# Retention output with tokens on partitions and statistics by VectorE

### Which function is being tuned?

```python
    o, r_new = retention_chunkwise(q, k, v, r0)          # (B, T, H, 512)
    o = layer_norm(o, ret_gn_gain.reshape(N_RET_HEADS, RET_DV))
    o = o.reshape(B, T, RET_V).astype(x.dtype)
    y_ret = (jax.nn.silu(g_ret) * o) @ w_ret_out

def layer_norm(x, g, b=None):
    xc = xf - jnp.mean(xf, axis=-1, keepdims=True)
    y = xc * lax.rsqrt(jnp.mean(xc * xc, axis=-1, keepdims=True) + EPS) * g
```

### Which lines change?

The retention output is computed with tokens on partitions: three matmuls of 512 columns put the prompt's two blocks of 128 tokens into two banks, and the sample's output already lies so. All three go into the tile `osb`. VectorE's statistics instructions take mean and variance of each token, ScalarE makes the reciprocal root and scales and shifts in place, TensorE transposes back in twelve 128 x 128 transposes, and one VectorE instruction for each 128 values multiplies by gain and gate. The matmuls for mean and variance, the centring, the squares and the separate normalising go. The places of two queries and of the state updates shift by a few matmuls, and some semaphores, tiles and orders change with it (left out here as far as nothing below speaks of them).

```diff
-QUERY_AT = ((0, 6), (1, 3), (4, 3), (5, 3))
-UPDATE_AT = ((1, 0), (1, 2), (1, 4), (1, 6), (4, 4), (4, 6), (5, 4), (5, 6))
+QUERY_AT = ((1, 0), (1, 5), (4, 3), (5, 3))
+UPDATE_AT = ((1, 0), (1, 3), (1, 5), (1, 7), (4, 3), (4, 5), (5, 3), (5, 5))
-BACK_AT, MEAN_AT, VAR_AT = (5, 7), (6, 5), (7, 7)
+BACK_AT = ((7, 5), (7, 6), (7, 7), (8, 4))
...
 # TensorE, late_out
-                for i in range(2):
-                    e = 2 * p + i
-                    o = aux[(A_P + p) % 3]
-                    pe.matmul(o[:, i * SEQ:(i + 1) * SEQ], vtok[:, 0, e * P:(e + 1) * P], stm[:, 0:SEQ], start=True, stop=False)
-                    mm = pe.matmul(o[:, i * SEQ + P:(i + 1) * SEQ], vtok[:, 1, e * P:(e + 1) * P], stm[:, SEQ:SEQ + P],
-                                   start=False, stop=True)
+                o = aux[(A_P + p) % 3]
+                mm = pe.matmul(o[:, :], stm[:, p * P:(p + 1) * P], vtok[:, 0, :], start=True, stop=(p == 0))
+                if p == 1:
+                    mm = pe.matmul(o[:, :], stm[:, SEQ:SEQ + P], vtok[:, 1, :], start=False, stop=True)
...
-            def late_back(l, hd):
-                pe.wait_ge(stat_read, l * STATS + (hd + (ST_X + 1)))
-                for e in range(4):
-                    mm = pe.transpose(aux[A_XT % 3][:, e * P:(e + 1) * P], xo[:, e * P:(e + 1) * P], con[:, C_ID:C_ID + P])
+            def late_back(l, hd, e):
+                aux_free(H, pos)
+                pe.wait_ge(o_normed, H * 3 + 3)
+                o = aux[pos % 3]
+                for c in range(2):
+                    pe.transpose(o[:, c * P:(c + 1) * P], osb[:, c, e * P:(e + 1) * P], con[:, C_ID:C_ID + P])
+                tokens = con[:, C_ID:C_ID + P].rearrange("p (i g t) -> p g i t", i=4, g=4)
+                pe.transpose(o[:, SEQ:SEQ + P], osb[:, 2, e * P:(e + 1) * P], tokens).then_inc(aux_done, 1)
-            def late_mean(l, hd):
-                for e in range(4):
-                    mm = pe.matmul(aux[A_MEAN % 3][:, 0:T], ones_v[:, :], oT[:, e, :], start=(e == 0), stop=(e == 3))
-            def late_var(l, hd):
-                for e in range(4):
-                    mm = pe.matmul(aux[A_VAR % 3][:, 0:T], ones_v[:, :], sqo[:, e, :], start=(e == 0), stop=(e == 3))
...
 # ScalarE
+            def rsqrt_of_tokens(H, n, c, table):
+                if table:
+                    log_exp_table()
+                act.wait_ge(mv_done, H * 2 + (n + 1))
+                act.activation(rs3[:, c], mv[:, c, 1], ACT.Ln, bias=eps[:, 0:1]).then_inc(ln_done, 1)
+                act.wait_ge(ln_done, H * 2 + (n + 1))
+                act.activation(rs3[:, c], rs3[:, c], ACT.Exp, scale=-0.5).then_inc(rs_done, 1)
+            def normalise_tokens(H, n, chunks):
+                act.wait_ge(nm_done, H * 2 + (n + 1))
+                for c in chunks:
+                    act.activation(osb[:, c, :], osb[:, c, :], ACT.Identity, bias=nm3[:, c:c + 1], scale=rs3[:, c:c + 1]).then_inc(o_normed, 1)
 # in late(l, hd, j, table)
+                if j == 3:
+                    rsqrt_of_tokens(H, 0, slice(0, 2), True)
+                if j == 4:
+                    normalise_tokens(H, 0, range(0, 2))
                 if j == 5:
                     act.wait_ge(stat_done, l * STATS + (hd + (ST_X + 1)))
-                    act.activation(xo[:, :], X[:, :], ACT.Copy).then_inc(stat_read, 1)
...
+                    act.activation(osb[:, 2, :], X[:, :], ACT.Copy).then_inc(stat_read, 1)
+                if j == 6:
+                    rsqrt_of_tokens(H, 1, slice(2, 3), table)
                 if j == 7:
-                    act.wait_ge(dve_aux, H * AUX_DVE + 22)
-                    act.activation(sqo[:, :, :], oT[:, :, :], ACT.Square).then_inc(sq_done, 1)
-                if j == 8:
-                    act.wait_ge(aux_done, H * AUX_HEAD + (A_VAR + 1))
-                    rsqrt(l, aux[A_VAR % 3][:, 0:T], None, hd + RS_RET, aux_read=H * AUX_ACT + 9)
+                    normalise_tokens(H, 1, range(2, 3))
...
 # VectorE
-            def centre(l, hd):
...
-            def normalise(l, hd, last=False):
...
+            def token_stats(l, hd, n, chunks):
...
+                for c in chunks:
+                    dve.bn_stats(bn[:, c, :], osb[:, c, :]).then_inc(bn_done, 1)
+            def token_mean_var(chunks):
+                for c in chunks:
+                    mean_var = dve.bn_aggr(mv[:, c, :], bn[:, c, :])
+                mean_var.then_inc(mv_done, 1)
+            def token_shift(l, hd, n, c):
+                dve.wait_ge(rs_done, H * 2 + (n + 1))
+                dve.scalar_tensor_tensor(out=nm3[:, c], in0=mv[:, c, 0], scalar=-1.0, in1=rs3[:, c],
+                                         op0=ALU.mult, op1=ALU.mult).then_inc(nm_done, 1)
+            def taps_and_tokens(l, hd, j, n):
+                if j == 2 or j == 6:
+                    chunks = range(0, 2) if j == 2 else range(2, 3)
+                    token_stats(l, hd, j // 4, chunks)
+                    dve.wait_ge(bn_done, H * 3 + chunks[-1] + 1)
+                    conv_taps(l, n)
+                    token_mean_var(chunks)
+                else:
+                    if j == 3:
+                        token_shift(l, hd, 0, slice(0, 2))
+                    conv_taps(l, n)
+            def gated_output(l, hd, e):
+                dve.wait_ge(sg_ready, H * 4 + 4)
+                dve.wait_ge(aux_done, H * AUX_HEAD + (pos + 1))
+                dve.scalar_tensor_tensor(out=go[:, hd * 4 + e, :], in0=aux[pos % 3][:, 0:T], scalar=g_(G_RET + hd * 4 + e),
+                                         in1=sg[:, e, :], op0=ALU.mult, op1=ALU.mult).then_inc(dve_aux, 1)
 # in VectorE's head(l, hd, first), after the split and the updates of step j
-                    conv_taps(l, taps[j])
+                        taps_and_tokens(l, hd - 1, j, taps[j])
                     if j == 6 and not first:
-                        centre(l, hd - 1)
+                        token_shift(l, hd - 1, 1, slice(2, 3))
+                    if j >= 8 and not first:
+                        for e in ((0, 1, 2), (3,), (), ())[j - 8]:
+                            gated_output(l, hd - 1, e)
 # after the last head of a layer
                 dve.wait_ge(sample_conv_step, (l + 1) * SAMPLE_OPS)
-                normalise(l, last, True)
+                for e in range(3):
+                    gated_output(l, last, e)
...
+                gated_low(1)
+                gated_output(l, last, 3)
+                gated_low(2)
```

More of the change, by code:

```diff
@@ L49 @@
 SIGS, SIG_G, SIG_GB, SIG_GA, SIG_GATE = 62, 8, 24, 32, 40
-SQS, SQ_RET, SQ_CONV, SQ_POST, SQ_FFN, SQ_POST2 = 44, 8, 12, 20, 28, 36
+SQS, SQ_CONV, SQ_POST, SQ_FFN, SQ_POST2 = 40, 8, 16, 24, 32
 STATS, ST_X, ST_CMEAN, ST_CVAR, ST_POST, ST_FFN, ST_POST2 = 10, 1, 5, 6, 7, 8, 9
-RSTDS, RS_RET, RS_CONV, RS_POST, RS_FFN, RS_POST2 = 9, 1, 5, 6, 7, 8
-AUX_HEAD, AUX_ACT, AUX_DVE = 31, 9, 22
+RSTDS, RS_CONV, RS_POST, RS_FFN, RS_POST2 = 5, 1, 2, 3, 4
+AUX_HEAD, AUX_ACT, AUX_DVE = 32, 7, 25
 ROPES, CONVS, POSTS = 12, TAPS, 16
@@ L63 @@
 FFN_FIRST = 3
-A_KT, A_KTS, A_S, A_V, A_VS, A_P, A_U, A_PU, A_U2, A_XT, A_MEAN, A_VAR = 0, 1, 2, 3, 6, 8, 10, 18, 20, 28, 29, 30
+A_KT, A_KTS, A_S, A_V, A_VS, A_P, A_U, A_PU, A_U2, A_O = 0, 1, 2, 3, 6, 8, 10, 18, 20, 28
 READER = ([("dve", 0), ("dve", 1), ("dve", 2), ("act", 0), ("act", 1), ("act", 2), ("dve", 3), ("dve", 4), ("act", 3), ("act", 4)]
           + [("dve", 5 + i) for i in range(8)] + [("act", 5), ("act", 6)] + [("dve", 13 + i) for i in range(8)]
-          + [("act", 7), ("dve", 21), ("act", 8)])
-BEFORE = {0: 30, 1: 28, 2: 29}
+          + [("dve", 21 + i) for i in range(4)])
+BEFORE = {0: 30, 1: 31, 2: 29}
 QUADS, QUAD = 4, 4
-QUERY_AT = ((0, 6), (1, 3), (4, 3), (5, 3))
-UPDATE_AT = ((1, 0), (1, 2), (1, 4), (1, 6), (4, 4), (4, 6), (5, 4), (5, 6))
+QUERY_AT = ((1, 0), (1, 5), (4, 3), (5, 3))
+UPDATE_AT = ((1, 0), (1, 3), (1, 5), (1, 7), (4, 3), (4, 5), (5, 3), (5, 5))
 PROMPT_STATE_AT = ((2, 3), (3, 3))
-BACK_AT, MEAN_AT, VAR_AT = (5, 7), (6, 5), (7, 7)
+BACK_AT = ((7, 5), (7, 6), (7, 7), (8, 4))
 C_COS, C_SIN, C_MASK, C_KDEC, C_KS, C_KM, C_VS, C_VM, C_QDEC, C_CD, C_ID = 0, 320, 640, 2432, 2440, 2444, 2448, 2449, 2452, 2708, 2712
@@ L119, in program @@
         ones_d = sb("ones_d", P)
-        ones_v = sb("ones_v", P)
         eps = sb("eps", 1)
         qz = sb("qz", 2, DB, 2 * DS)
+        bn = sb("bn", 3, 6)
+        mv = sb("mv", 3, 2)
+        rs3, nm3 = sb("rs3", 3), sb("nm3", 3)
         sts = sb("sts", P)
@@ L149, in program @@
         vhs = sb("vhs", 2, DV, dtype=F32R, offset=tmp_at)
-        xo = sb("xo", DV)
         vtok = sb("vtok", 3, DV)
@@ L154, in program @@
         state = [sb(f"state{i}", QUAD, DV) for i in range(2)]
+        vdup_at = at[0]
+        vdup = sb("vdup", 4, 2, P)
+        cw = sb("cw", KT * (1 + TAPS), offset=vdup_at)
         sg_at = at[0]
         sg = sb("sg", 4, T)
-        oT_at = at[0]
-        oT = sb("oT", 4, T)
+        osb = sb("osb", 3, DV)
         past = sb("past", KT, DB, DS, offset=sg_at)
```

(141 more changed lines are left out.)

### What does the profiler show before the change?

How to read it: one execution, slowest core, us unless ns; L and a number is a source line. 1 busy time by engine, 2 the same in 40 slices (tenths; PEclk the granted TensorE clock), 3 DMA queues, 4 the chain that set the end, 5 groups by cost and what they waited for, 6 DMA issues and landing times.

```text
span 1625.4 us, 28225 instructions
## 1 busy us (share of the span) xinstructions
PE 1559.7 (96%) x10008; PEld 1433.0 (88%) x10008; DVE 1133.8 (70%) x1684; ACT 666.1 (41%) x973; POOL 285.8 (18%) x257
## 2 busy tenths in 40 slices
PE   6988999999999999999989999999999999999997
PEld 5987878786899999999979979687779998999997
DVE  6999887887767577654456988779786675555544
ACT  4323434353455353433343335253445544444433
POOL 6971100001110019910000400001020100000000
PEclk8999999999999999999999999999999999999999
DMA  6444846556344424444435555647364442444443
GB/s 258 143 170 143 292 149 241 194 209 238 124 143 149 171 92 155 153 144 156 156 116 165 199 185 219 220 170 281 136 219 156 149 137 79 160 151 143 154 156 114
DMA packets 64562, 275.69 MB, mean 170 GB/s; under 512 B 7232, under 2 KB 7232, under 8 KB 55232
## 3 DMA queue, kind: packets, MB, share of 16 engines
q1 hardware_dynamic: 52560, 192.17, 34.7%
q0 software_dynamic: 11888, 82.04, 14.0%
HBM read 230.30 MB, written 43.89 MB: 169 GB/s over the span
## 4 chain that ended last, share of the span: by engine, by line
PE 77%; DVE 10%; issue 6%; DMA 4%; ACT 2%; DVEq 0%; POOL 0%; ACTq 0%
PE bank L414 22%; PE bank L416 21%; PE bank L415 21%; DMA rs_out<-state 3%; DVE wlo L1032 2%; DVE acc L1067 2%; PE bank L551 2%; DMA state<-r_in 2%; PE bank L448 1%; PE bank L586 1%; PE bank L568 1%; DVE state L1098 1%; PE bank L534 1%; PE bank L503 1%; DVE x L1336 1%
## 5 line engine op out<-in xcount | busy, mean ns | idle before, releaser
L414 PE MATMUL bank<-hhi,whi 128*128 128x320 f32 x2016 | 656.7, 326 | 11.8 <-DVE wlo L1032 9.2
L1032 DVE TENSOR_TENSOR wlo<-wring,whi 128x1024 fp32r<-128x1024 f32 x363 | 475.0, 1312 | 257.0 <-ACT whi L769 203.0
L416 PE MATMUL bank<-hhi,wlo 128*128 128x320 f32 x2016 | 624.8, 310 | 0.0
L415 PE MATMUL bank<-hlo,whi 128*128 128x320 f32 x2016 | 624.5, 310 | 0.0
L414 PEld LDWEIGHTS bank<-hhi,whi 128*128 128x128 f32 x2016 | 380.1, 189 | 73.1 <-issue 58.3
L415 PEld LDWEIGHTS bank<-hlo,whi 128*128 128x128 f32 x2016 | 380.7, 189 | 6.5 <-issue 3.8
L416 PEld LDWEIGHTS bank<-hhi,wlo 128*128 128x128 f32 x2016 | 380.1, 189 | 0.0
L769 ACT ACTIVATE whi<-wring 128x1024 fp32r<-128x1024 f32 x264 | 277.5, 1055 | 236.9 <-PE bank L416 236.5
L1067 DVE SCALAR_TENSOR_TENSOR acc<-up,par,acc 128x256 f32<-128x256 f32 x480 | 230.0, 544 | 0.0
L795 ACT ACTIVATE whi<-wring 128x1024 fp32r<-128x1024 f32 x96 | 101.4, 1056 | 99.6 <-PE bank L416 99.6
L799 ACT ACTIVATE sig<-bank 128x320 f32<-128x320 f32 x92 | 40.3, 438 | 209.0 <-PE bank L416 195.5
(11 more groups left out here) (155 smaller groups left out, 2012.2 us busy)
## 6 DMA issues: line engine op xcount, KB each, us to landing
wring<-w SPq DMA_DIRECT2D x364, 512.0 KB, 3.3
state<-r_in POOLq DMA_DIRECT2D x32, 1024.0 KB, 7.0
rs_out<-state POOLq DMA_DIRECT2D x32, 1024.0 KB, 5.4
rp_out<-pst POOLq DMA_DIRECT2D x8, 512.0 KB, 7.6
us<-c_in POOLq DMA_DIRECT2D x2, 1216.0 KB, 5.8
cs_out<-us POOLq DMA_DIRECT2D x2, 1216.0 KB, 8.2
cp_out<-up POOLq DMA_DIRECT2D x2, 1144.0 KB, 4.6
con<-consts POOLq DMA_DIRECT2D x1, 1420.0 KB, 9.7
```

What stands on the lines that cost most here:

```text
L414: pe.matmul(bank[g][:, 0:T], whi[j][:, k, :], hi, start=start and k == 0, stop=False)
L415: pe.matmul(bank[g][:, 0:T], whi[j][:, k, :], lo, start=False, stop=False)
L416: mm = pe.matmul(bank[g][:, 0:T], wlo[j][:, k, :], hi, start=False, stop=stop and k == n - 1)
L1032: return dve.tensor_tensor(dst, value, hi.bitcast(F32), ALU.subtract)
```

### How long did it take before?

| | |
|---|---|
| time, median of 3 runs | 1622.85 us (1619.75 to 1623.2) |
| the profiled execution, own time and span | 1627.17 us, span 1625.4 us |
| busy: TensorE matmul | 1559.7 us, 96% |
| busy: TensorE weight load (overlaps) | 1433.0 us, 88% |
| busy: VectorE | 1133.8 us, 70% |
| busy: ScalarE | 666.1 us, 41% |
| busy: GpSimd | 285.8 us, 18% |
| chain that ended last: TensorE, VectorE, issue, DMA, ScalarE | 77%, 10%, 6%, 4%, 2% |
| mean granted TensorE clock | 0.989 |

### What was expected?

The prediction took TensorE to set the time in the heads' stretch: 27 us saved, less 16 us of new wait, plus 5 us from updates' waits, gives 16 us less, 1607 us, range 1592 to 1621.

### What happened to the run time?

Run time went up by 3.3%.

The changed kernel took 1679.08 us (1674.83 to 1681.84) against 1623.03 us for the kernel before in the same comparison: a recorded ratio of 1.0331, 95% interval 1.0315 to 1.0346 (the two medians alone give 1.0345). It is slower by 56 us where I had forecast 16 us faster.

What follows compares the result with a forecast made beforehand.

Steps and rivals of the forecast that it cites:

- The matmul work saved: In the heads on TensorE: mean and variance matmuls removed, transposes 1.3 us; 3.4 us a head, 27 us for eight heads.
- The wait of the first transposes back: In unit 7, TensorE waits for the sample rows' statistics and scaling: up to 3 us a head, taken as 2, 16 in all.
- the other engines' savings are off the path: In the heads' stretch, where TensorE sets the time: savings on engines other than TensorE counted for nothing in the sum.
- The new places of queries and updates: Among the heads' matmuls: shorter waits of the updates for VectorE, which cost 13.7 us before; 5 us taken off.
- The reason that I gave: For the 5 us: the later query and wider spacing of the updates put TensorE work between them.
- The way to the other side: Unit 7's wait exceeds 4 us a head as VectorE arrives later, and the output projection stalls: about 1632 us; slower 0.11.
- The stall behind the last head: After the last head: its gating also stalls the output projection; part of the case at about 1632 us.

### Why was the prediction wrong?

The main cause: the change took matmul work from TensorE and gave it up to three new waits in each head, 62.4 us in all, with some 19 us more of work at the lower clock behind them, because what TensorE now needs stands in the wrong place in the queues of VectorE and ScalarE. Moving only the sample's statistics one step earlier and the four gated reads of a head ahead of the weight splits, with all of the new computation kept, brought the time from 1679 to 1625.7 us, 0.9994 of the kernel before (0.9976 to 1.0011). This kernel is called the one with mended orders below.

- **The matmul work saved** I had put at 27 us. That term was about right. With mended orders TensorE's busy time is 28.9 us below that of the kernel before (1530.8 and 1559.7 us). Busy time also moves with the clock; with half of the time at 1.2 GHz taken off, the saving comes to 33 us against the kernel before, and to 28 us against the kernel before with the new places of queries and updates (estimates from the traces' record of the clock). With two of the convolution's taps moved as well, the time is 0.9932 of before (0.9903 to 0.9962).
- **The wait of the first transposes back** I had named, with its chain, as up to 3 us a head, and entered as 2 us, 16 us in all. It came to 32.5 us. In six heads the bound nearly held: 2.4 to 3.2 us, 2.8 on average. In the last head of each layer it was 7.8 us, and these I had not worked out: eight tap instructions stand there instead of six ahead of the last step of the statistics, and ScalarE does a table load of 1.28 us for the sigmoid, a gate, a copy of 1.26 us and a weight split between the reciprocal root and the scaling.
- **The step that failed** is "the other engines' savings are off the path", which put 29.9 us of waits for VectorE's reads at nothing. I counted VectorE's new gated output as cheaper work and did not ask which bank each read frees. The normalised values now lie in the three banks through which all of the retention work goes, four blocks for three banks. The fourth block's transposes wait for the first read (10.3 us), and the next head's key transposes wait for the last two (19.6 us). VectorE had the fourth block before it and sat idle 2.46 us, since the split ahead in its queue was waiting for ScalarE, which was waiting for TensorE's unit to end. Putting this one read ahead of the split took the time from 1679 to 1649.2 us. The Trainium skill's "PSUM — Partial Sum Buffer", section "Engine vs sequencer instructions", says that VectorE's and ScalarE's queues are strictly first in, first out; the trace agrees, with the 2.46 us for which a read that had its data did not start.
- **The clock** was not in my sum. TensorE was busy at 1.2 GHz, where a weight matmul steps by 0.27 instead of 0.15 us, for 30.5 us in the kernel before and for 68.5 us in the changed one: some 19 us lost, at half of the difference. The changed kernel and the one with mended orders issue the same 9864 matmul records, but busy time is 1546.5 us in the one and 1530.8 us in the other, with mean granted clocks of 0.974 and 0.986 and 68.5 and 37.9 us at 1.2 GHz; half of that difference is 15.3 of the 15.7 us. So the waits here cost more than their length: the read put ahead of the split removed 19.6 us of waits, and 8.3 us of busy time went with them. The Trainium skill's "TensorE: Matmul & The Clock Gate", section "Part 1: The HAM clock gate", gives two levels, 1.2 and 2.4 GHz, set by how busy the array has been; the granted clock agrees in its two levels, 0.50 behind the wait of 2.80 us in the third head and 1.00 ahead of it.
- **The new places of queries and updates** I had put at 5 us faster. Alone, in the kernel before, they gave 0.9972 (0.9946 to 0.9998), 5.7 us. The reason that I gave was at most half of it: there TensorE's wait for VectorE before the state updates fell from 13.7 to 8.9 us, but its waits for the states' DMA rose from 4.3 to 7.3 us, and most of the gain in the profiled executions was busy time at the same 10008 matmul records, half of that by the clock. So the size came out in part by luck. In the changed kernel this gain was not to be had: the same wait was 16.5 us. What VectorE does just ahead of those updates is new (it waits for ScalarE's table load and reciprocal root in step 3, 12.7 us over eight heads); that this is the reason was read from the trace and not tried by itself.
- **The way to the other side** that I gave, a wait in unit 7 of over 4 us a head and a stall behind the last head, at 1632 us, had the right kind of cause but the smaller part of it: half of the new waiting was for bank reads that it did not mention. The stall behind the last head did not come: TensorE's two waits for the last gated values, 2.2 us before, are gone after.

What stays open: the last heads keep a wait of 3.5 us each after all that was tried, and whether ScalarE's order alone would remove it was not tried.

### What carries over to other kernels?

When work moves from a bound engine to one with spare time, follow every buffer that the moved work now holds: who frees it, what stands ahead of that instruction in its queue, and what that one waits for in turn. A read that frees a bank belongs ahead of work that waits for a later event; the order of a few instructions decided 53 us here, twice what the change could save. Price new waits on TensorE above their length: here 62.4 us of them came with some 19 us lost to the lower clock.

### What did the runs show of the hardware?

- One statistics instruction over 128 x 512 took 0.68 us and one aggregation of 6 values 0.17 us, so the statistics were never the load; VectorE's busy time fell by 6.7 us.
- Not every long wait lowered the clock. In the third head a wait of 2.80 us brought it to 0.50, while the 1.51 and 3.27 us that followed did not; with the first of these three gone, the other two, then 2.94 and 3.27 us, were followed by 0.50. And in two heads of the changed kernel the clock fell to the lower level right behind a wait of 0.98 and of 0.97 us. What decides was not tried.
- An fp32 transpose of 128 x 128 costs 0.11 us on the chain at full clock (0.44 us for four), so that twelve instead of four cost only 0.9 us a head; this held in the changed kernel.
